# Stick-breaking attention: the keep probabilities stay in the score's PSUM bank and the scan reads them there

**Trace summary.** The page is one execution under the profiler, slowest core; times in us unless marked ns, Lnnn a source line. Parts: engine busy times, 40 slices in busy tenths (PEclk is TensorE's granted clock), DMA queues, the critical chain, the costliest instruction groups (busy, mean ns, idle before and its releaser), DMA issues. The chain is left out here.

```text
span 665.1 us, 10547 instructions; the slowest of 8 cores (656.3 to 665.1 us)
## 1 busy us (share of the span) xinstructions
PE 623.6 (94%) x4164; PEld 579.4 (87%) x4164; DVE 408.6 (61%) x691; ACT 325.4 (49%) x585; POOL 136.8 (21%) x98
## 2 busy tenths in 40 slices
PE   7999999999999999899999998889899899988993
PEld 6899899899899898799999998878888799988982
DVE  3643043044054577766666559889988987568764
ACT  4542032033043676655544568457667667454341
POOL 0000000000000000001010014597787863011300
PEclk9999999999999999999999999789999999989997
DMA  8696085883462533821111065387767526763321
GB/s 226 228 249 168 27 191 146 261 190 96 127 159 64 176 96 96 207 64 33 33 33 33 1 190 158 96 255 221 222 162 225 184 66 209 234 221 111 125 82 64
DMA packets 40384, 95.19 MB, mean 143 GB/s; under 512 B 2896, under 2 KB 19664, under 8 KB 37776
## 3 DMA queue, kind: packets, MB, share of 16 engines
q1 hardware_dynamic: 40336, 94.53, 48.8%
HBM read 76.69 MB, written 17.83 MB: 142 GB/s over the span
## 5 line engine op out<-in xcount | busy, mean ns | idle before, releaser
L725 POOL TENSOR_TENSOR ring_w_lo<-ring_w_raw,ring_w_hi 128x1024 fp32r<-128x1024 f32 x12 | 30.6, 2547 | 394.3 <-ACT ring_w_hi L719 394.3
L752 PE MATMUL job<-xo_hi,ring_w_hi 128*128 128x256 f32 x288 | 85.4, 297 | 0.0
L753 PE MATMUL job<-xo_lo,ring_w_hi 128*128 128x256 f32 x288 | 82.3, 286 | 0.0
L754 PE MATMUL job<-xo_hi,ring_w_lo 128*128 128x256 f32 x288 | 82.3, 286 | 0.0
L1451 POOL TENSOR_TENSOR w<-w,sb_keep 128x512 f32<-128x512 f32 x40 | 53.4, 1340 | 37.5 <-DVE sb_keep L1372 26.3
L1178 ACT ACTIVATE block_T<-turn 128x512 fp32r<-128x512 f32 x48 | 28.8, 600 | 63.2 <-PE turn L1098 62.5
L1098 PE MATMUL turn<-ident,w 128*128 128x128 f32 x320 | 49.9, 279 | 9.5 <-POOL w L1451 5.3
L752 PEld LDWEIGHTS job<-xo_hi,ring_w_hi 128*128 128x128 f32 x288 | 56.3, 195 | 1.5
L725 DVE TENSOR_TENSOR ring_w_lo<-ring_w_raw,ring_w_hi 128x1024 fp32r<-128x1024 f32 x38 | 48.7, 1287 | 13.8 <-ACT ring_w_hi L719 13.6
L753 PEld LDWEIGHTS job<-xo_lo,ring_w_hi 128*128 128x128 f32 x288 | 56.2, 195 | 0.8
L754 PEld LDWEIGHTS job<-xo_hi,ring_w_lo 128*128 128x128 f32 x288 | 55.9, 194 | 0.0
(11 more groups left out here) (368 smaller groups left out, 1880.6 us busy)
## 6 DMA issues: line engine op xcount, KB each, us to landing
ring_w_raw<-in_w_gate SPq DMA_DIRECT2D x24, 512.0 KB, 4.8
ring_w_raw<-in_w_last SPq DMA_DIRECT2D x21, 512.0 KB, 4.3
ring_w_raw<-in_w_own SPq DMA_DIRECT2D x20, 512.0 KB, 3.6
vb<-v_stage SPq DMA_DIRECT2D x16, 512.0 KB, 4.1
sb_v<-vb SPq DMA_DIRECT2D x8, 1024.0 KB, 10.3
sb_k<-kb SPq DMA_DIRECT2D x14, 512.0 KB, 7.4
x_raw<-in_xT SPq DMA_DIRECT2D x12, 512.0 KB, 5.5
kb<-kv_w_raw SPq DMA_DIRECT2D x8, 512.0 KB, 6.2
```

The costliest lines, as they stand in the source:

```text
L725: dve.tensor_tensor(lo, self.raw[u % self.RAW], as_f32(hi), ALU.subtract).then_inc(self.low_done[u % 2], 1)
L752: pe.matmul(bank, wh, xh, start=(k == 0), stop=False)
L753: pe.matmul(bank, wh, xl, start=False, stop=False)
L754: mm = pe.matmul(bank, wl, xh, start=False, stop=(k == KT - 1))
```

**Timings so far.**

- time, median of 3 runs: 669.28 us (668.37 to 724.53)
- the profiled execution: its time, its span: 666.9 us, 665.1 us
- spans of the eight cores: 656.3 to 665.1 us
- busy over the span: PE, DVE, ACT, POOL: 94%, 61%, 49%, 21%
- mean granted TensorE clock, core 4 (the slowest): 0.978
- first and last of the 40 scans start at: 399.2 us, 541.9 us

**Reference program.**

```python
def fn(scores, q_pos, k_pos):                    # stick-breaking weights
    z = scores * scale
    strict = k_pos < q_pos
    log_beta = jax.nn.log_sigmoid(z)
    log_keep = jnp.where(strict, jax.nn.log_sigmoid(-z), 0.0)
    after = lax.cumsum(log_keep, axis=log_keep.ndim - 1, reverse=True) - log_keep
    return jnp.where(strict, jnp.exp(log_beta + after), 0.0)
...
o_b = _sweep_query_blocks(q_sb, k_sb, v_sb, _stick_breaking_weights(1.0 / math.sqrt(SB_HEAD_DIM)))
```

**Change tried.** ScalarE does the sigmoid for `w` first, and then overwrites the score bank with sigmoid(-z), after a wait on its own first sigmoid (`parted`). The scan reads that bank and writes to `keep` in SBUF; its second operand is `own_key` in SBUF in all five blocks (in MIDDLE and START it is bypassed). The wait on GpSimd's earlier product (`weighted`) goes from ScalarE to VectorE, ahead of the scan. TensorE's wait before it overwrites a score bank is on the scan of the block three before. The two-column product gets an accumulated output that nothing reads.

```diff
 def break_scores(h, b):                                    # TensorE
-                pe.wait_ge(freed, sc - 2)
+                if sc < BLOCKS * H + 3:
+                    pe.wait_ge(freed, sc - 2)
+                else:
+                    pe.wait_ge(scanned, broken(h, b) - 2)
...
 def sigmoids(h, b):                                        # ScalarE
             act.wait_ge(scored, sc + 1)
-            if h > H:
-                act.wait_ge(weighted, min(broken(h, b) - 3, broken(h, 0)))
-            at = block_at(b) + (0, 1, 2, 2, 2)[b]
-            act.activation(keep[:, at:at + B], sps[sc % 3][:], ACT.Sigmoid, scale=-scale).then_inc(keep_done, 1)
             act.wait_ge(turned, after("turn", h - 2, b))
             at = block_at(b)
-            act.activation(w[u][:, at:at + B], sps[sc % 3][:], ACT.Sigmoid, scale=scale).then_inc(freed, 1)
+            act.activation(w[u][:, at:at + B], sps[sc % 3][:], ACT.Sigmoid, scale=scale).then_inc(parted, 1)
+            act.wait_ge(parted, broken(h, b) + 1)
+            act.activation(sps[sc % 3][:], sps[sc % 3][:], ACT.Sigmoid, scale=-scale).then_inc(keep_done, 1)
...
 def scan(h, b):                                            # VectorE
             row = keep[:, at:at + B][:, ::-1]
+            ps = sps[(BLOCKS * h + b) % 3][:, ::-1]
+            if h > H:
+                dve.wait_ge(weighted, min(sc - 3, broken(h, 0)))
...
-                dve.tensor_tensor_scan(row, row, row, first, ALU.mult, ALU.bypass).then_inc(scanned, 1)
+                dve.tensor_tensor_scan(row, ps, own_key[:, 0:B], first, ALU.mult, ALU.bypass).then_inc(scanned, 1)
...
-                dve.tensor_tensor_scan(row, row, own_key[:, b * B:(b + 1) * B][:, ::-1], first, ALU.mult, ALU.add
+                dve.tensor_tensor_scan(row, ps, own_key[:, b * B:(b + 1) * B][:, ::-1], first, ALU.mult, ALU.add
                                        ).then_inc(scanned, 1)
...
-                dve.tensor_scalar(keep[:, 2 * B + 1:ROW + 3:3 * B + 1], own_upper_lower, keep[:, 0:1], None, ALU.mult
-                                  ).then_inc(carried, 1)
+                dve.tensor_scalar(keep[:, 2 * B + 1:ROW + 3:3 * B + 1], own_upper_lower, keep[:, 0:1], None, ALU.mult,
+                                  ALU.max, accum_out=own_key[:, 3 * B + 2:3 * B + 3]).then_inc(carried, 1)
...
 def weigh(h, b):                                           # GpSimd
             pool.wait_ge(scanned, broken(h, b) + 1)
-            pool.wait_ge(freed, sc + 1)
+            pool.wait_ge(parted, broken(h, b) + 1)
...
 # TensorE, ahead of the last stage
-        pe.wait_ge(sig.freed, BLOCKS * HEADS)
+        pe.wait_ge(sig.scanned, BLOCKS * H)
```

More of the change, by code:

```diff
@@ L921, in attend @@
     v_loaded = [c.sem(f"v_loaded{u}") for u in range(2)]
+    parted = c.sem("parted")
     keep_done, scanned, carried, weighted = c.sem("keep_done"), sig.scanned, c.sem("carried"), c.sem("weighted")
```

**Outcome.** Faster: a run takes 2.9% less time than it did.

The changed kernel takes 649.25 us (median of 4 runs, 647.97 to 649.82) against 669.65 us for the kernel before (median of 4 runs, 668.37 to 724.53). Without the execution of 724.53 us, whose three neighbours have a median of 669.28 us, the ratio is 0.9708, 95% interval 0.9687 to 0.9729: faster by 2.9%. The changed kernel's profiled execution took 649.2 us, with spans of 641.7 to 647.4 us on the eight cores.

The account below looks back on a forecast made before the run. TensorE was taken to bound the stretch, but not alone (busy 136.1 of 150 us, VectorE 137.4, GpSimd 107.6). Two thirds of TensorE's 13.9 us idle time, 9 us, came off: 669.3 - 9 = 660 us, range 651 to 668.

Parts of the forecast that it names:

- the mechanism: Stick-breaking stretch: scans with both operands in SBUF, long while GpSimd works, reach TensorE as late transposes or splits.
- the scans are stretched by GpSimd, and would all take 1.27 us from PSUM: Block scans: 1.27 us with GpSimd idle, 1.95 us with it at work; from PSUM about 1.27 us every time.
- the 25 us expected from VectorE: VectorE's 40 scans: 75.8 - 40 x 1.27 = 25 us of work taken away.
- the product loses 4 of 8.2 us: VectorE's two-column product: loses perhaps 4 of its 8.2 us.
- a later keep sigmoid and banks held until the scan count against it: Each block: keep sigmoid 0.6 us later, after its own first sigmoid; score bank held until the scan.
- the way to 685 us: Scans from PSUM stay long, and held banks delay TensorE's scores 0.4 us in 40 blocks, 16 us; over 2% slower 0.05.
- the last sum: TensorE in the stretch: two thirds of its idle time, 9 us, comes back: 669.3 - 9 = 660.
- two terms that could come back: TensorE in the stretch: at most 13.9 us of idle time and part of the clock (5% of 136 us, 7 us).

**Why the prediction was wrong.**

The prediction named the mechanism and missed the size: 660 us with a range of 651 to 668, measured 649.25. The main cause of the gain of some 20 us is that the scan takes one operand from PSUM and so no longer waits for GpSimd. With that operand put back in SBUF, and everything else as changed, the mean span of the cores (those at a granted clock above 0.97) rose from 644.5 to 658.7 us; with the product's old form put back as well it was 662.5 us, and 663.0 us for the kernel before. So the operand's place is worth 14.2 to 17.3 of the 18.5 us between the two kernels, depending on the form of the product beside it.

- **That the scans are stretched by GpSimd, and would all take 1.27 us from PSUM: right.** They took 1.22 and 1.28 us on average, none over 1.29; the 25 us expected from VectorE were 25.2 (75.8 to 50.6). Put back in SBUF, they averaged 1.94 us. Before the change, 31 of the 40 scans of the slowest core took 1.33 to 3.38 us, and each of these ended 1.08 or 1.09 us after the GpSimd instruction that was running when it started. This agrees with the Trainium skill, "SBUF — State Buffer", section "Who interferes with whom": a VectorE instruction with two SBUF inputs contends with a GpSimd instruction that reads SBUF, one with at most one SBUF input and outside the two-port modes does not, and the one that comes second is blocked until the other is done.
- **That the product loses 4 of 8.2 us: a little low.** It lost 5.8. Its share of the time was small: alone, on the kernel before, the new form of the product brought 3.5 us of span, and once the scans were short, 0.7 us, which is about the error.
- **That a later keep sigmoid and banks held until the scan count against it: not seen.** The kernel with only the new order and waits, both operands still in SBUF, had a span of 662.5 us against 663.0. In the changed kernel TensorE has no idle time ahead of any matmul that makes scores, so the banks, released by the scan, did not hold it up, and the scans from PSUM are short: neither half of the way to 685 us came true.
- **The failed step is the last sum, "I take two thirds of the idle time, 9 us".** It had named two terms that could come back, 13.9 us of TensorE's idle time and some 7 us of clock; it took two thirds of the first and nothing of the second, without a reason. On the core that was the slowest before, TensorE's idle time in the stretch fell from 13.9 to 3.1 us, by 10.8 and not by 9. Its busy time fell by 8.0 us, with the same 999 matmul records; the clock that had not been granted there before makes up 6.8 of these (against the 7 that were named), and 1.2 us stay unexplained. 10.8 + 8.0 = 18.8 us is the change of the stretch. Another 1.9 us of that core's span lies outside of it, 1.1 ahead and 0.8 behind, and was not looked into.
- **Why the clock came back whole.** Before the change it fell to half three times in the stretch on that core (at 417.9, 441.8 and 530.6 us). The first two falls came while TensorE stood still, the third 0.7 us after it had; the three waits, one for VectorE's split and two for GpSimd's product, were 2.7, 1.9 and 1.9 us long. One such fall, of the kernel before:

```profile
438.00:440.00 2.00, 2.00 (x18) 1.92 (x16) 2.00 (x2) 1.58 (x3) 1.92 (x2) 1.00 1.06 238
440.00:442.00 2.00, 0.27 (x3) 0.07 (x1) 1.97 (x4) 0.00 (x0) 1.92 (x2) 0.96 0.91 209
442.00:444.00 2.00, 1.83 (x7) 1.64 (x8) 1.24 (x2) 0.68 (x2) 2.00 (x2) 0.50 1.02 406
444.00:446.00 2.00, 2.00 (x13) 2.00 (x12) 0.89 (x2) 2.00 (x4) 1.82 (x3) 0.69 1.00 414
446.00:448.00 2.00, 2.00 (x19) 1.96 (x18) 2.00 (x1) 0.27 (x2) 1.71 (x1) 1.00 0.88 354
```

  The columns are the stretch, its length, busy us with the number of instructions of PE, PEld, DVE, ACT and POOL, then TensorE's granted clock, the DMA share and GB/s. 0.27 us of work in 2 us, then 0.50 and 0.69 of the clock. So the same long waits gave both the idle time and the slow matmuls, and a change that takes the waits away gets both. In the changed kernel the longest wait of TensorE in the stretch is 1.1 us, and the clock does not fall there on any of the eight cores. How much clock such waits cost is not fixed: between 3.4 and 6.8 us of the stretch on the eight cores of the kernel before, with much the same idle time (14 to 15 us), and the core of this account is among those that lost the most.
- **Open.** An added VectorE instruction of 0.76 us ahead of each scan, which reads PSUM and leaves GpSimd alone, cost the changed kernel 7.7 us of span; the long scans cost 14.2 us for a like amount of VectorE time (30.5 and 26.9 us). On one core the difference is 6.6 us in the stretch: 3.1 us of idle time of TensorE, and 3.5 us of busy time, with two falls of the clock under the long scans and none under the added instruction. Whether the long waits come from the unevenness of the scans or from GpSimd being blocked in turn (its work in the stretch is 113.8 us with the long scans, 93.9 us without) was not tried.

**What to carry to other kernels.**

Where VectorE and GpSimd work at the same time, compare the shortest and the mean duration of each instruction: the scan with two SBUF operands, which swung from 1.2 to 3.4 us, was waiting for the other engine, and its duration on the page was not its work. Look whether the long ones all end the same time after an instruction of the other engine, as they did here (1.08 or 1.09 us). Moving one operand to PSUM, where a producer can leave it there without an extra copy, removed the wait, and no cost of it was seen here. In sizing such a change, add to TensorE's idle time what its clock loses behind the same waits (here 3.4 to 6.8 us beside some 14 us of idle time).

**What the runs showed of the hardware.**

- ScalarE wrote its sigmoid back into the PSUM bank that it read, and the scan from there took 1.22 to 1.28 us for 512 columns, as long as an undisturbed one from SBUF (1.21 to 1.27). The scan takes nearly twice the split's 0.67 us for the same columns; the Trainium skill, "DVE: opcode table, instruction layouts, handler registers and perf-mode slots", section "Datapath and trigger behaviour", says that the built-in scan program runs at half throughput, and these durations agree.
- A product of two columns took 507 to 2173 ns in its plain form and 216 to 218 ns, with 82 more for reading the accumulator, in the form with an accumulated output. The Trainium skill, "SBUF — State Buffer", section "Who interferes with whom", names the first form among those that can take the port pair shared with GpSimd, and leaves the second out of them. The durations agree: before the change each of the 8 plain products of the slowest core ended 0.02 or 0.03 us after a GpSimd instruction, and in the other form all took the same time, GpSimd at work or not.
- GpSimd's instructions became shorter without being changed (a wait counts in their durations too): its two 64x256 instructions of the gate took 1.48 and 1.58 us on average before and 0.86 and 1.23 us after, its 128x512 product 1.34 and 1.24 us.
